# A hybrid decoder step: the down tiles' additions placed before the fourth convolution, the second silu after the weights' splits

## What was changed

On VectorE `ffn_conv` is called twice in a step: for the tiles 0, 1 and 2, then, after `ffn_add` (from step 1 on), for tile 3. The sampled rows' convolution goes with tile 3. On ScalarE the silu of tile 3 is taken after the two splits of the down weights instead of before them, and the sampled rows' silu with it. The other engines' programs are the same.

```diff
-            def ffn_silu(sample):
-                for a in (1, 3):
-                    e.wait_ge(v2a, c(v2a))
-                    act(fc[:, a, :], fc[:, a, :], ACT.Silu).then_inc(a2v, 1)
-                if sample:
+            def ffn_silu(a, sample):
+                e.wait_ge(v2a, c(v2a))
+                act(fc[:, a, :], fc[:, a, :], ACT.Silu).then_inc(a2v, 1)
+                if sample and a == 3:
                     e.wait_ge(s_v2a, c(s_v2a))
                     act(sw[:, 4:6, 0, :], sw[:, 2:4, 0, :], ACT.Silu).then_inc(s_a2v, 1)
...
                 for i in range(NF // 2 - 1):
                     ffn_up(b, i + 1)
-                    ffn_silu(sample)
+                    ffn_silu(1, sample)
                     for j in range(2):
                         e.wait_ge(slab_done[j], c(slab_done[j]))
                         split_w(j)
                         if sample:
                             c.skip(raw_used[j], 1)
+                    ffn_silu(3, sample)
                     ffn_hidden()
...
-            def ffn_conv(i, sample):
-                for a, tile in ((0, 2 * i), (1, 2 * i + NF), (2, 2 * i + 1), (3, 2 * i + NF + 1)):
+            def ffn_conv(i, sample, tiles):
+                for a in tiles:
+                    tile = 2 * i + a // 2 + NF * (a % 2)
...
-                if sample:
+                if sample and 3 in tiles:
...
                 for i in range(NF // 2):
-                    ffn_conv(i, sample)
+                    ffn_conv(i, sample, (0, 1, 2))
                     if i:
                         ffn_add()
+                    ffn_conv(i, sample, (3,))
                     ffn_hidden(sample)
```

More of the change, by code:

```diff
@@ L1768, in ffn_conv @@
                         e.sem_inc(v2a, 1)
-                    c.skip(slab_done[a % 2], 1)
-                if sample:
+                    if a == 0:
+                        for j in range(2):
+                            c.skip(slab_done[j], 2)
+                if sample and 3 in tiles:
                     new = psum[:, 6, 0:4 * 2 * B].rearrange("p (j h b) -> p h j b", j=2, h=2)[:, :, :, 0:B]
[L1772 to L1775, removed]
+                    pair = slice(2 * i, 2 * i + 2)
+                    u = sup.rearrange("p (h m) b -> p h m b", h=2)[:, :, pair, :]
+                    st = sffn[:, :, :].rearrange("p (h m) (b r) -> p h m b r", h=2, r=2)[:, :, pair, :, :]
+                    w = [fcw[:, :].rearrange("p (t h m) -> p t h m", t=3, h=2)[:, t, :, pair].unsqueeze(3)
                          .broadcast_to([P, 2, 2, B]) for t in range(3)]
```

## The computation

```python
def causal_dwconv(u, prev, w):
    ...
    out = w[0] * ext[:, 0:T]
    for j in range(1, K):
        out = out + w[j] * ext[:, j:j + T]
...
    xf = rmsnorm(x, P['norm_ffn'][l])
    up = xf @ P['w_up'][l]
    upc, ffn_new = causal_dwconv(up, ffn_prev, P['ffn_conv_w'][l])
    u, gt = jnp.split(upc, 2, axis=-1)
    x = x + (jax.nn.silu(gt) * u) @ P['w_down'][l]
```

## Where the time went without the edit

| what | before |
|---|---|
| median of 3 runs | 4489.83 us (4485.03 to 4490.52) |
| profiled execution's own time / span | 4489.42 / 4487.5 us |
| granted TensorE clock, mean | 0.95 |
| busy, share of span | PE 88%, PEld 71%, DVE 51%, ACT 33%, POOL 32% |
| chain that ended last, by engine | PE 68%, DVE 16%, issue 4%, POOL 4%, ACT 4%, DMA 2% |

### One profiled run, no edit

How to read it: one execution, slowest core, us unless ns; L and a number is a source line. 1 busy time by engine, 2 the same in 40 slices (tenths; PEclk the granted TensorE clock), 3 DMA queues, 4 the chain that set the end, 5 groups by cost and what they waited for, 6 DMA issues and landing times.

```text
span 4487.5 us, 57158 instructions
## 1 busy us (share of the span) xinstructions
PE 3971.4 (88%) x21386; PEld 3202.4 (71%) x21386; DVE 2308.7 (51%) x4622; ACT 1499.2 (33%) x2943; POOL 1450.7 (32%) x1233
## 2 busy tenths in 40 slices
PE   3699988889889998888979998889997999888997
PEld 3579966767667976577757896567774799656775
DVE  1245653548536663576553665344555456445554
ACT  1243333422334333323234333332223433333332
POOL 6233122345324112244424312134441331214442
PEclk9899998999989999999989999889998999989998
DMA  2320021343232012343322102122222300312231
GB/s 64 129 76 25 1 95 47 89 125 97 94 99 62 2 62 62 118 156 108 127 85 85 29 1 89 43 80 81 84 81 80 89 16 1 104 45 81 90 93 63
DMA packets 457442, 331.66 MB, mean 74 GB/s; under 512 B 18692, under 2 KB 421006, under 8 KB 454838
## 3 DMA queue, kind: packets, MB, share of 16 engines
q1 hardware_dynamic: 457166, 328.00, 23.8%
HBM read 306.43 MB, written 21.73 MB: 73 GB/s over the span
## 4 chain that ended last, share of the span: by engine, by line
PE 68%; DVE 16%; issue 4%; POOL 4%; ACT 4%; DMA 2%; DVEq 0%; SPq 0%; ACTq 0%; POOLq 0%
PE psum L666 67%; POOL wlo L571 3%; DVE xlo L1487 2%; DVE zr L1490 2%; DVE xT L1487 2%; PE psum L670 2%; ACT whi L1106 1%; DVE shifted L1487 1%; DVE sev L2144 1%; DVE ws L1487 1%; DMA wraw<-in_w_up 1%; DVE stage L1487 1%; POOL stage L495 1%; DVE zr L1760 1%; DVE S L1696 1%
## 5 line engine op out<-in xcount | busy, mean ns | idle before, releaser
L571 POOL TENSOR_TENSOR wlo<-wraw,whi 128x1024 fp32r<-128x1024 f32 x480 | 1169.2, 2437 | 2477.4 <-ACT whi L1106 2476.8
L666 PE MATMUL psum<-xhi,whi 128*128 128x512 f32 (+1 forms) x3136 | 1249.4, 398 | 93.4 <-DVE xlo L1487 63.1
L666 PE MATMUL psum<-xlo,whi 128*128 128x512 f32 (+1 forms) x3136 | 1221.0, 389 | 0.0
L666 PE MATMUL psum<-xhi,wlo 128*128 128x512 f32 (+1 forms) x3136 | 1218.1, 388 | 0.0
L1106 ACT ACTIVATE whi<-wraw 128x1024 fp32r<-128x1024 f32 x480 | 507.4, 1057 | 1300.8 <-PE psum L666 1202.3
L666 PEld LDWEIGHTS psum<-xhi,whi 128*128 128x128 f32 x3136 | 595.2, 190 | 291.9 <-issue 85.3
L666 PEld LDWEIGHTS psum<-xhi,wlo 128*128 128x128 f32 x3136 | 596.6, 190 | 123.2
L666 PEld LDWEIGHTS psum<-xlo,whi 128*128 128x128 f32 x3136 | 597.6, 191 | 112.4 <-issue 1.9
L1487 DVE TENSOR_TENSOR xT<-xT,psum 128x512 f32<-128x512 f32 x416 | 285.9, 687 | 211.5 <-PE psum L666 172.0
L1760 DVE TENSOR_SCALAR zr<-zr,fcw 128x512 f32<-128x512 f32 x176 | 95.6, 543 | 570.1 <-POOL fcarry L608 565.9
L666 PE MATMUL psum<-hhi,whi 128*128 128x512 f32 x704 | 288.4, 410 | 92.9 <-DVEq L1812 75.5
(11 more groups left out here) (303 smaller groups left out, 4691.4 us busy)
## 6 DMA issues: line engine op xcount, KB each, us to landing
wraw<-in_w_up SPq DMA_DIRECT2D x176, 512.0 KB, 3.8
wraw<-in_w_in SPq DMA_DIRECT2D x104, 512.0 KB, 3.9
wraw<-in_w_down SPq DMA_DIRECT2D x88, 512.0 KB, 3.5
wraw<-in_w_out SPq DMA_DIRECT2D x32, 512.0 KB, 4.0
wraw<-in_wq SPq DMA_DIRECT2D x32, 512.0 KB, 4.1
wraw<-in_wo SPq DMA_DIRECT2D x32, 512.0 KB, 4.0
kkn_y<-in_x_prompt SPq DMA_DIRECT2D x4, 2048.0 KB, 9.3
xT_scratch<-xT SPq DMA_DIRECT2D x4, 2048.0 KB, 7.6
```

What stands on the lines that cost most here:

```text
L571: return e.tensor_tensor(wlo[i][:, :, :], wraw[i][:, :, :], whi[i][:, :, :].bitcast(F32), ALU.subtract).then_inc(lo_ready[i], 1)
L666: return e.matmul(out, lhsT, rhs, start=start, stop=stop)
```

## On the chip

The kernel now needs 0.98% more time.

The changed kernel takes 4529.89 us (median of 4 runs, 4527.12 to 4537.18), the kernel before, run beside it, 4487.43 us: a ratio of 1.0098, 95% interval 1.008 to 1.0115. It is 42.5 us slower, where 13 us were forecast, and above the forecast range.

What follows compares the result with a forecast made beforehand. The prediction took TensorE to bound the feed-forward steps: 4489.8 - 36 (plain steps) + 49 (third block), about 4503 us. Range 4470 to 4522 us; chances: faster 0.20, within 0.2% 0.25, slower 0.55.

Steps and rivals of the forecast that it cites:

- TensorE's stop at the fifth down tile: Fourth block and plain steps of the first two: wait for the first tile's bank, 1.7 us recorded, 2.0 counted, goes.
- GpSimd's weight split holds the moved fourth convolution: After the last addition: the 2.1 us convolution is held, ending about 5.2 us after the last down tile.
- the late hidden tiles come back as a wait of 0.3 us: Hidden tiles some 2 us later delay the next weights' split on ScalarE; say 0.3 us returns as a wait.
- 21 plain steps gain 1.7 us each: About 21 of 27 steps outside the third block gain 1.7 us each, 36 us in all.
- the steps with VectorE's long side work: Six of the 27 steps, with long side work, are bound by VectorE and gain nothing.
- bank 6 comes free 6.4 us after the last down tile: Third block: sampled convolution moves behind the additions; next step's first sampled product waits for bank 6 until then.
- nine steps lose 6.4 - 1.0 = 5.4 us: Third block: new wait for bank 6 less the old stop, counted as 1.0 us (0.8 recorded); 49 us in all.
- The sum: Whole kernel: 36 us gained in plain steps, 49 us lost in the third block, giving about 4503 us.

## Review

### Why the prediction was wrong

The main cause of the measured outcome: in the third block the change moved the sampled rows' convolution, which frees PSUM bank 6, behind the down tiles' additions, and TensorE's first product of the next step needs that bank. In nine steps it stood still for 6.2 to 6.7 us and then ran for 3 to 6 us at a granted clock of 0.50. With the sampled convolution alone moved back ahead of the additions the kernel took 4449.87 us, against 4529.89 us with the whole change and 4487.7 us before.

- That TensorE's stop at the fifth down tile, whose bank the late first addition frees, goes in plain steps, and is worth 1.7 to 2.0 us: right. A plain step of the fourth block went from 34.6 to 32.8 us.
- That GpSimd's weight split holds the moved fourth convolution: right, a multiply-add took 2.72 us instead of 0.76 us. The Trainium skill's page "SBUF — State Buffer", section "SBUF: two separate sides", calls the port pair that VectorE and GpSimd share an exclusive lock, whose loser blocks for the whole instruction; the trace agrees, the held multiply-add ended about half a microsecond after the split.
- That the late hidden tiles come back as a wait of 0.3 us at the next weights: not so in the fourth block, where no wait is left. The split ended 10.6 us after the last down tile, just in time.
- That 21 plain steps gain 1.7 us each, 36 us in all, and the steps with VectorE's long side work nothing: too much. With the third block left in its old order, the change gave 26.7 us. In the fourth block eight steps gained 1.85 us each; the first block gained 5 to 7 us in the profiled runs, the second nothing. In the second block three steps gained 1.4 to 2.1 us each, about as forecast, but four others lost 0.6 to 2.7 us each, and the forecast has no such loss. The trace of the first block shows a possible reason: TensorE's waits for GpSimd's split rose from 14.1 to 22.6 us there, and where VectorE's side work follows the later hidden tiles, that split took 4.4 us instead of the 3.8 us of before. No run isolated this, and the cause of these losses stays open.
- That bank 6 comes free 6.4 us after the last down tile and nine steps lose 6.4 - 1.0 = 5.4 us, 49 us: the mechanism and the wait were right (waits of 6.2 to 6.7 us, and stops of 0.8 us that went), the price was not. With products without use in the wait, so that TensorE did not stand still but had to wait for the bank as long, the nine steps lost 49.4 us, the forecast sum; without them 69.2 us. **The step that failed is this one: it charged the wait and put at nothing the slow clock behind it, which took 20 us by the traces and 14 us by the medians of runs.** The trace of the kernel before held this price: in the first step of its third block TensorE waits 6.50 us for the same bank, and behind that wait some ten products run 0.43 us apart, not 0.23 us, at a granted clock of 0.50; four stops of 4.3 to 8.6 us in its first two blocks have such products behind them too. By these numbers a stop costs an estimated 2 us on top of the wait (ten times 0.20 us), and nine of them 18 us; the forecast had read the third block only from a later step on.
- The sum: forecast -36 + 49 = +13 us; measured by runs -26.7 + 68.9 = +42.2 us. Of the 29 us between them, 20 are the third block's (49 against 69) and 9 the plain steps'.

The Trainium skill's page "TensorE: Matmul & The Clock Gate", section "Part 1: The HAM clock gate", says that the throttled clock is the default and that activity releases it, with the two levels 1.2 and 2.4 GHz; the trace agrees, 0.50 behind the stops of 6.2 us, 1.00 again further into the products that follow, and 1.00 throughout where the stops last 1.7 us.

### What to carry to other kernels

When work is moved on an engine, list every semaphore that it raises, and ask of each who waits for it, in every variant of the loop: here a release of 0.2 us rode along with a convolution, only in the block with the sampled rows, and alone turned a gain of 38 us (4487.7 to 4449.9 us) into a loss of 42. A small release goes as early as its data allow, whatever it is written beside. A new stop of TensorE is priced with the slow products behind it, which here were some 40% on top of the wait (19.8 on 49.4 us, by the traces). Before such a price is called unknown, look through the whole trace of the kernel before for one stop of that length: here the first of ten like steps had it, and the nine others did not.

### What the runs showed of the hardware that was not expected

- A stop of TensorE of 6.2 us was followed by 3 to 6 us at a granted clock of 0.50, in which products of 512 columns start 0.43 us apart instead of 0.23; stops of 1.7 us in the feed-forward of the kernel before left the clock at 1.00.
- Products without use in the stop, up to 0.8 us before its end, kept the clock at 1.00, and the kernel was 14.3 us faster for 216 products more (4515.6 against 4529.9 us).
